# Loads of the mLSTM moved into the GLA's forward sweep, and tokens transposed ahead at two later stage starts

## The chip, the cores and the metric

The program runs on the 8 cores of one Trainium2 chip. Each core works alone on its own inputs: there are no collectives. Cores 2b and 2b+1 share batch element b; the odd one gets the tokens in reversed order, so that each core writes half of the output rows of its batch element. The metric is the device time of the slowest core in microseconds (us).

## The reference, cut to what matters

One layer of a diffusion backbone over 4096 latent tokens of width 1024 and 256 context tokens:

```python
mod = silu(c) @ w_ada + b_ada                      # six rows: sh1, sc1, g1, sh2, sc2, g2
u   = rms_norm(x) * (1 + sc1) + sh1                # same for the context, with c_ctx
p   = split(u @ w_in)    # GLA q k v gate lr | mLSTM q k v gate gates | two branch gates
o   = gla both ways over rows, from the context's final states (chunked scan)
h   = mlstm both ways over columns, the same way; q and k through a 3-tap conv and silu
y   = sig(p_a) * ((rms(o) * silu(p_g)) @ w_br_gla) + sig(p_b) * ((rms(h) * sig(p_o)) @ w_br_m)
x   = x + g1 * (y @ w_out)
x   = x + g2 * swiglu(rms_norm(x) * (1 + sc2) + sh2)
out = rms_norm(x)
```

## The kernel before, in words

It is written in plain engine programs: for each phase there is one function per engine (`on_sp`, `on_pool`, `on_pe`, `on_act`, `on_dve`) that issues that engine's instructions in a fixed order, with semaphore waits written by hand. A phase ends with a barrier of all engines (`phase_end`). There are four phases.

**`ada_phase`** computes the shift and scale rows. **`gla_phase`** has a backward sweep over 34 tiles of 128 tokens (norm, transposition through a DMA, projections, states; every normed tile is also stored to `u_scr` in DRAM) and a forward sweep of 16 steps, t = 0 to 15, over this core's own tokens. A forward step loads its saved tiles two steps ahead on SP (`load2`, L283 to L290), waits on SP for the step's output and stores it (L299, L300). POOL scales the state (`Sf`, L331) and multiplies the gate by the norm's weights (L336); PE runs scores, gate and outputs (L456, L470, L483 to L486) and the key-value product (L495); DVE updates the state (L723), from which POOL makes the next `Sf`. So POOL, PE and DVE form a loop from step to step.

**`mlstm_phase`** has a backward sweep over 17 tiles of 256 tokens, j = 0 (the context) to 16, and a forward sweep of 16 steps, L = 0 to 15. At its start SP loads the gates' inputs (`gl`, L899 to L903) and the norm's weights (L904), then the tokens of tiles 0, 1 and 2, and POOL loads all weights of the phase, cast from float32 (`wm` for keys, values and queries, L974, and `wmo` for the output gate, L976). The tokens of a tile come as DMA transposes from `u_scr`, in column order, two pieces for the context tile and up to six for the others (L912 to L920), into one of three buffers `uc`; tile j + 3 is loaded when tile j's values are done (L909). PE begins with `gates()` (L1059 to L1064), whose results go through ACT (L1243 to L1259), and then runs for each tile `keys` (L1076), `kv` (L1119), `queries` (L1086) and `values` (L1098). ACT and DVE do the conv's taps (L1267, L1356, L1358) out of the PSUM banks. Values and states of each tile go to DRAM (`v_scr`, `cb_scr`). Meanwhile POOL casts the weights of later phases from DRAM to DRAM, some with every tile (`casts`, L1033 and L1037; the first are held back by `mid`, a result of the gates), and after the last values it loads the branch gates' weights over `wm` (L1014).

The forward sweep reads values and states back from DRAM and the tokens as four transposes per step (`load2`, L943 to L945). PE's order in a step is `outs` (L1187 on), `kv2`, `scores`, one piece of the adaLN rows (`adaln`, L1224, whose weights `load_ada` brings through three buffers, L880), and `gate` (L1168). The first step's `scores`, `adaln` and `gate` stand ahead of `outs(0)`. `load_ada(n)` for n of 3 and more waits until the adaLN product two halves back is done.

**`tail`** has eight groups of 256 tokens, g = 0 to 7 (branch gates, two branch projections, output projection), then the feed-forward part. SP loads a group's tokens and both branches' outputs as three transposes (`loads`, L1600, L1603, L1606) into single buffers; the tokens of group g + 1 wait until group g's branch gates are done. Ahead of the loop SP issues `loads(0)`, 24 weight loads (L1640), three rows of the modulation (L1642), two loads of x (L1611) and 16 loads of the first feed-forward weights `wfa` (L1592).

The order of the work around the change is thus set by the engines' own programs and by two DMA queues: SP's, which is the hardware queue here, and POOL's, which does every load that casts.

Of the kernel before, what the change touches and what calls it, by code (L numbers as in the profile page):

```python
# [7 lines left out]
F32 = mybir.dt.float32  # L8
# [19 lines left out]
def build():  # L28
# [35 lines left out]
    with ExitStack() as st0:  # L64
# [121 lines left out]
        def gla_phase(st, SHSC, w, wg, wup, s_gw, wG, uT0, wm):  # L186
# [60 lines left out]
            def on_sp():  # L247
# [48 lines left out]
                for t in range(16):  # L296
                    if t + 2 < 16:
                        load2(t + 2)
                    sp.wait_ge(s["y"], t + 1)  # L299
                    sp.dma_start(out=ygla_scr[t * 128:(t + 1) * 128, :], in_=yb[t % 2]).then_inc(s_yst[t % 2], 16)  # L300
# [4 lines left out]
            def on_pool():  # L305
# [19 lines left out]
                for t in range(16):  # L325
# [10 lines left out]
                    pool.tensor_tensor(out=G[t % 2][:], in0=G[t % 2][:], in1=gnorm[:], op=ALU.mult).then_inc(s["gg"], 1)  # L336
                pool.wait_ge(s_wc, 24 * 16)
# [448 lines left out]


# [3 lines left out]
        def mlstm_phase(st, wm, wmo, uT0, sccs):  # L791
            mnorm = alloc(st, "mnorm", [128, D], F32)
            gl = alloc(st, "mgl", [128, 17, 2, 16], F32)
# [8 lines left out]
            uc = [alloc(st, "uc%d" % i, [128, 8, 288], BF16) for i in range(3)]  # L802
# [32 lines left out]
            s_gl, s_mn, s_wk, s_wv, s_wq = sem("m_gl_in"), sem("m_norm_in"), sem("m_wk_in"), sem("m_wv_in"), sem("m_wq_in")  # L835
# [4 lines left out]
            s_u = [sem("m_u_in%d" % i) for i in range(3)]  # L840
# [6 lines left out]
            ucv = u_scr[TC:TC + T, :].rearrange("(r c) d -> c r d", c=64)  # L847
# [50 lines left out]
            def on_sp():  # L898
                sp.dma_start(out=gl[:, 0, :, :], in_=g_scr[0:TC, :].rearrange("(t p) x -> p t x", p=128)).then_inc(s_gl, 16)  # L899
                gv = g_scr[TC:TC + T, :].rearrange("(r l k c) x -> c r l k x", l=16, k=2, c=2)  # L900
                for c2 in range(2):
                    for k_ in range(2):
                        sp.dma_start(out=gl[c2 * 64:(c2 + 1) * 64, 1:17, k_, :], in_=gv[c2][:, :, k_, :]).then_inc(s_gl, 16)  # L903
                sp.dma_start(out=mnorm[:], in_=vbc_d[0:1, 4096:5120].to_broadcast([128, 1024])).then_inc(s_mn, 16)  # L904

                def load(j):
                    b = j % 3
                    if j >= 3:
                        sp.wait_ge(s["vp"], 4 * (j - 2))  # L909
                    if j == 0:  # L910
                        for t in range(2):
                            sp.dma_start_transpose(out=uc[b][:, :, 16 + 128 * t:144 + 128 * t], in_=u_scr[t * 128:(t + 1) * 128, :]).then_inc(s_u[b], 16)  # L912
                        return
                    c0 = 4 * (16 - j)
                    if j < 16:
                        sp.dma_start_transpose(out=uc[b][:, :, 0:16], in_=ucv[c0 - 1][48:64, :]).then_inc(s_u[b], 16)
                    for c in range(4):
                        sp.dma_start_transpose(out=uc[b][:, :, 16 + 64 * c:80 + 64 * c], in_=ucv[c0 + c]).then_inc(s_u[b], 16)
                    if j > 1:
                        sp.dma_start_transpose(out=uc[b][:, :, 272:288], in_=ucv[c0 + 4][0:16, :]).then_inc(s_u[b], 16)  # L920

                for j in range(3):
                    load(j)
                for j in range(NJ):
                    if j >= 1:
# [3 lines left out]
                    if j + 3 < NJ:  # L929
                        load(j + 3)  # L930
                    if j >= 1:
# [4 lines left out]
                def load2(L):  # L936
                    b = L % 2
                    if L >= 2:
                        sp.wait_ge(s["op"], 2 * (L - 1))
                        sp.wait_ge(s["kv2"], min(2 * (L - 1), 30))  # L940
                        sp.wait_ge(s["den"], L - 1)
                    for c in range(4):
# [1084 lines left out]
```

## Time and profile before

| what | value |
|---|---|
| device time, median of 3 runs | 2044.43 us (lowest 2043.68) |
| the profiled execution's own device time | 2039.19 us |
| span of the profiled core (core 7, the slowest) | 2038.1 us |
| spans of the eight cores | 2009.1 to 2038.1 us |
| TensorE (PE) busy | 1706.5 us, 84% of the span |
| VectorE (DVE), ScalarE (ACT), GpSimd (POOL) busy | 45%, 36%, 27% |
| DMA moved | 269.67 MB, mean 132 GB/s |

All positions below are us from the span's start on core 7. A wait of an engine is the idle time ahead of an instruction, with what released it. The granted clock is a share of TensorE's full 2.4 GHz.

### The profile page before, as it was taken

How to read it: one execution, taken by the hardware profiler on the slowest of the kernel's cores; microseconds unless marked ns; L12 is line 12 of the kernel's file. 1: busy time of each engine (PE TensorE's matmuls, PEld its weight loads, DVE VectorE, ACT ScalarE, POOL GpSimd, SP SyncE). 2: the span in 40 equal slices, each digit the busy share in tenths (PEclk: the TensorE clock that was granted, in tenths of full speed). 3: DMA queues.
4: the chain of work that ended last, by engine and by line, in shares of the span. 5: the costliest groups of instructions: out<-in, count | busy, mean ns of one | idle time of the engine just before them, and what ended most of it. 6: DMA issues, size and time to landing. Idle time of an engine off the chain costs nothing. (4 is left out here: it accounts for less than half of the span.)

```text
span 2038.1 us, 37130 instructions; the slowest of 8 cores (2009.1 to 2038.1 us)
## 1 busy us (share of the span) xinstructions
PE 1706.5 (84%) x12470; PEld 1071.0 (53%) x12470; DVE 917.9 (45%) x1773; ACT 724.5 (36%) x1577; POOL 546.1 (27%) x589
## 2 busy tenths in 40 slices
PE   8488888886771398699399995699999999999998
PEld 3256666764550265466255554588875444444443
DVE  1355567664551165477256762144454232231313
ACT  0255566653662144355145553023231212121211
POOL 4122335453774021234356561001011000000000
PEclk9699999998996699899699997799999999999999
DMA  9657666566447989997875655745459521030201
GB/s 243 136 114 146 135 146 177 168 174 169 159 156 103 110 116 135 137 153 144 150 186 168 185 165 120 210 107 142 104 140 245 195 64 41 21 83 1 83 1 62
DMA packets 275585, 269.67 MB, mean 132 GB/s; under 512 B 181315, under 2 KB 207975, under 8 KB 274664
## 3 DMA queue, kind: packets, MB, share of 16 engines
q1 hardware_dynamic: 258888, 226.69, 42.9%
q0 software_dynamic: 16512, 40.61, 14.9%
q8 instruction: 104, 1.70, 0.4%
q14 instruction: 81, 0.66, 0.1%
HBM read 199.99 MB, written 91.52 MB: 143 GB/s over the span
## 5 line engine op out<-in xcount | busy, mean ns | idle before, releaser
L1753 PE MATMUL ps<-sb_u2T,sb_big 128*128 128x512 bf16 x768 | 166.4, 379 | 0.0
L1870 DVE TENSOR_TENSOR sb_ws<-sb_ws,ps 128x512 bf16<-128x512 f32 x88 | 60.3, 688 | 214.9 <-PE ps L1753 213.1
L1707 PE MATMUL ps<-sb_uT,sb_big 128*128 128x256 bf16 x1024 | 118.6, 280 | 41.1 <-DMA sb_uT<-u_scr 41.1
L312 POOL TENSOR_TENSOR sb_u<-sb_xt,sb_big 128x1024 bf16<-128x1024 f32 x34 | 79.9, 2350 | 263.1 <-DVE sb_xt L628 263.1
L1707 PEld LDWEIGHTS ps<-sb_uT,sb_big 128*128 128x128 bf16 x1024 | 102.6, 100 | 57.1 <-issue 41.4
L1798 ACT ACTIVATE sb_ws<-ps 128x512 f32<-128x512 f32 x88 | 52.2, 598 | 220.0 <-PE ps L1753 217.4
L1098 PE MATMUL ps<-sb_big,sb_uc 128*128 128x512 bf16 x544 | 122.2, 379 | 2.0 <-DVE sb_macc L1358 1.3
L1753 PEld LDWEIGHTS ps<-sb_u2T,sb_big 128*128 128x128 bf16 x768 | 75.2, 98 | 90.6
L1896 POOL TENSOR_TENSOR sb_ws<-sb_ws 128x1024 bf16<-128x1024 f32 x16 | 37.6, 2351 | 312.6 <-DVE sb_ws L1834 312.6
L1076 PE MATMUL ps<-sb_uc,sb_big 128*128 128x258 bf16 x544 | 73.8, 299 | 56.2 <-DMA sb_uc<-u_scr 56.2
L988 POOL TENSOR_SCALAR sb_cbo<-sb_mC,sb_mmid 128x256 bf16<-128x256 f32 x64 | 58.0, 915 | 230.6 <-DVE sb_mn L1378 101.3
L1764 PE MATMUL ps<-sb_wb,sb_ws 128*128 128x512 bf16 x512 | 115.7, 379 | 4.4 <-DVE sb_ws L1870 4.4
L1753 PE MATMUL ps<-sb_u2T,sb_wfa 128*128 128x512 bf16 x448 | 99.5, 383 | 5.5 <-DVE sb_ws L1823 3.6
L639 DVE TENSOR_TENSOR_SCAN sb_X<-sb_am,sb_spx 128x516 f32<-128x516 f32 x52 | 64.0, 1232 | 70.8 <-ACT sb_spx L538 69.8
L1076 PEld LDWEIGHTS ps<-sb_uc,sb_big 128*128 128x128 bf16 x544 | 57.0, 106 | 69.6 <-issue 56.9
L1356 DVE SCALAR_TENSOR_TENSOR sb_macc<-ps,sb_vpp,sb_macc 128x256 f32<-128x256 f32 (+1 forms) x132 | 54.9, 416 | 71.8 <-ACT sb_macc L1267 67.5
L1098 PEld LDWEIGHTS ps<-sb_big,sb_uc 128*128 128x128 bf16 x544 | 51.8, 98 | 65.2 <-issue 8.1
L1842 DVE TENSOR_TENSOR sb_ws<-ps,sb_ws 128x512 f32<-128x512 f32 x32 | 22.1, 692 | 140.7 <-PE ps L1707 140.7
L1764 PEld LDWEIGHTS ps<-sb_wb,sb_ws 128*128 128x128 bf16 x512 | 49.8, 98 | 65.7 <-issue 6.3
L1267 ACT ACTIVATE sb_macc<-ps,sb_vpp 128x256 f32<-128x256 f32 x68 | 38.1, 560 | 109.4 <-PE ps L1076 109.4
L1753 PEld LDWEIGHTS ps<-sb_u2T,sb_wfa 128*128 128x128 bf16 x448 | 43.8, 98 | 60.5 <-issue 9.2
L536 ACT ACTIVATE sb_spx<-ps 128x512 f32<-128x512 f32 x52 | 30.8, 592 | 122.4 <-PE ps L376 122.4
(243 smaller groups left out, 3694.6 us busy)
## 6 DMA issues: line engine op xcount, KB each, us to landing
sb_xs<-x SPq DMA_DIRECT2D x32, 512.0 KB, 4.8
wfi_bf<-w_ffn_in POOLq DMA_DIRECT2D x16, 704.0 KB, 17.8
sb_awa<-w_ada SPq DMA_DIRECT2D x22, 512.0 KB, 5.0
u_scr<-sb_u SPq DMA_DIRECT2D x34, 256.0 KB, 4.7
sb_wa<-w_ada SPq DMA_DIRECT2D x16, 512.0 KB, 18.6
sb_big<-w_in POOLq DMA_DIRECT2D x32, 256.0 KB, 23.4
st_scr<-sb_stash SPq DMA_DIRECT2D x16, 512.0 KB, 3.5
sb_xt<-st_scr SPq DMA_DIRECT2D x16, 512.0 KB, 3.4
```

The costliest lines, as they stand in the source:

```text
L312: pool.tensor_tensor(out=u[i % 3][:], in0=xt[i % 2][:], in1=SH[c_], op=ALU.add).then_inc(s["u"], 1)
L639: dve.tensor_tensor_scan(out=flat(X[d]), data0=flat(am), data1=flat(spx[d]), initial=0.0, op0=ALU.mult, op1=ALU.add).then_inc(s["X"], 1)
L988: pool.tensor_scalar(out=cbo[j % 2][:, h, :], in0=C[1][:, h, :], scalar1=mid[:, cc, 4 + h:5 + h], scalar2=None, op0=ALU.mult)
L1076: mm = pe.matmul(pb[:, 0:258], lhsT=wm[:, kc, K0 + h * 128:K0 + h * 128 + 128], rhs=u[:, kc, 15:273], start=(kc == 0), stop=(kc == 7))
L1098: mm = pe.matmul(pb[:, :], lhsT=u[:, kc, 16 + 128 * t:144 + 128 * t], rhs=wm[:, kc, V0 + half * 512:V0 + half * 512 + 512], start=(kc == 0 ...
L1267: act.activation(out=acc[n % 3][:, :], in_=ps[cbank[n]][:, 1:257], func=AF.Identity, scale=cwf(4 + ci, 1), bias=cbf(4 + ci)).then_inc(s["a ...
L1356: dve.scalar_tensor_tensor(out=a_, in0=x0, scalar=cwf(w, 0), in1=a_, op0=ALU.mult, op1=ALU.add).then_inc(s["tap1"], 1)
L1707: mm = pe.matmul(pb[:, cc * 256:(cc + 1) * 256], lhsT=w_[:, kc, c + cc * 128:c + cc * 128 + 128], rhs=rhs[:, kc, :], start=(kc == 0), stop ...
L1753: mm = pe.matmul(pb[:, :], lhsT=w_[:, kc, c:c + 128], rhs=u2T[q % 2][:, kc, :], start=(kc == 0), stop=(kc == 7))
L1764: mm = pe.matmul(pb[:, :], lhsT=hT[:, f, t * 128:(t + 1) * 128], rhs=wfo_of(f)[:, half * 512:(half + 1) * 512], start=(f == 0), stop=(f == ...
L1798: act.activation(out=sa[n % 2], in_=ps[bk["fa"][n]][:, :], func=AF.Silu).then_inc(s["sa"], 1)
L1870: dve.tensor_tensor(out=hT[:, f, :], in0=sa[n % 2], in1=ps[bk["fb"][n]][:, :], op=ALU.mult).then_inc(s["hT"], 1)
```

## The change

In the GLA's forward sweep, SP now also loads the mLSTM's gate inputs (steps 1 to 4) and transposes the tokens of the mLSTM's tiles 0, 1 and 2 (steps 6, 8 and 10), and POOL loads `wm` in 16 DMAs, one at the end of each step. `wmo` stays at the mLSTM's start. PE begins the mLSTM with the keys of tile 0 and runs the gates' products behind them, in other PSUM banks. In the mLSTM's backward sweep SP issues the first two adaLN loads and the output-gate tokens of steps 0 and 1 at tile 13; the values and states of tiles 15 and 16 are no longer stored and read back, since the forward steps 0 and 1 use them where they lie. In forward step 12 SP transposes the tail's first tokens. In the tail, `loads(0)` no longer has them, the modulation's rows are loaded behind `loads(1)`, and `wfa` is loaded in group 2 instead of ahead of the loop.

```diff
@@ gla_phase, on_sp, forward sweep
                     if t + 2 < 16:
                         load2(t + 2)
+                    if t == 1:
+                        sp.wait_ge(s_gst, 16)
+                        sp.dma_start(out=gl_m[:, 0, :, :], in_=g_scr[0:TC, :].rearrange("(t p) x -> p t x", p=128)).then_inc(s_gl, 16)
+                    if 1 <= t <= 4:
...
+                        sp.dma_start(out=gl_m[c2 * 64:(c2 + 1) * 64, 1:17, k_, :], in_=gv[c2][:, :, k_, :]).then_inc(s_gl, 16)
+                    if t in (6, 8, 10):
+                        tokens_c(uc, s_u, t // 2 - 3)
                     sp.wait_ge(s["y"], t + 1)
@@ gla_phase, on_pool, forward sweep
                     pool.tensor_tensor(out=G[t % 2][:], in0=G[t % 2][:], in1=gnorm[:], op=ALU.mult).then_inc(s["gg"], 1)
+                    if t == 0:
+                        pool.wait_ge(s["v"], 2 * NI)
+                    kc, c = t // 2, t % 2 * 1024
+                    pool.dma_start(out=wm[:, kc, c:c + 1024], in_=win_d[kc * 128:(kc + 1) * 128, 3104 + c:4128 + c]).then_inc(s_wkvq, 16)
@@ new, what load(j) of the mLSTM did
+        def tokens_c(uc, s_u, j):
+            b = j % 3
+            if j == 0:
+                for t in range(2):
+                    sp.dma_start_transpose(out=uc[b][:, :, 16 + 128 * t:144 + 128 * t], in_=u_scr[t * 128:(t + 1) * 128, :]).then_inc(s_u[b], 16)
+                return
+            c0 = 4 * (16 - j)
+            if j < 16:
+                sp.dma_start_transpose(out=uc[b][:, :, 0:16], in_=ucv[c0 - 1][48:64, :]).then_inc(s_u[b], 16)
+            for c in range(4):
+                sp.dma_start_transpose(out=uc[b][:, :, 16 + 64 * c:80 + 64 * c], in_=ucv[c0 + c]).then_inc(s_u[b], 16)
+            if j > 1:
+                sp.dma_start_transpose(out=uc[b][:, :, 272:288], in_=ucv[c0 + 4][0:16, :]).then_inc(s_u[b], 16)
@@ mlstm_phase, on_sp
-                for j in range(3):
-                    load(j)
                 for j in range(NJ):
-                    if j >= 1:
+                    if j == 13:
+                        load_ada(0)
+                        load_ada(1)
+                    if 1 <= j <= 14:
...
                     if j + 3 < NJ:
-                        load(j + 3)
-                    if j >= 1:
+                        sp.wait_ge(s["vp"], 4 * (j + 1))
+                        tokens_c(uc, s_u, j + 3)
+                    if j == 13:
+                        tokens2(0)
+                        tokens2(1)
+                    if 1 <= j <= 14:
                         sp.wait_ge(s["cb"], j)
...
-                load_ada(0)
-                load_ada(1)
...
-                for L in range(2):
-                    load2(L)
+                load2(2)
+                load2(3)
                 sp.wait_ge(s["kv"], len(upd))
                 load_ada(2)
                 for L in range(16):
...
                     if L + 2 < 16:
+                        tokens2(L + 2)
+                    if 4 <= L + 2 < 16:
                         load2(L + 2)
+                    if L == 12:
+                        sp.dma_start_transpose(out=uT0[:], in_=u_scr[TC:TC + 256, :]).then_inc(s_uT, 16)
@@ mlstm_phase, on_pool
-                for c, n, sm in ((K0, 512, s_wk), (V0, 1024, s_wv), (Q0, 512, s_wq)):
-                    for kc in range(8):
-                        pool.dma_start(out=wm[:, kc, c:c + n], in_=win_d[kc * 128:(kc + 1) * 128, 3104 + c:3104 + c + n]).then_inc(sm, 16)
@@ mlstm_phase, on_pe (the gates' products and copies move from banks 0, 1, 2 to 5, 6, 7)
-                gates()
-                pe.wait_ge(s["ekl"], 1)
-                pe.wait_ge(s["iq"], 1)
-                pe.wait_ge(s["totS"], 1)
-                pe.wait_ge(s_wk, 128)
+                pe.wait_ge(s_wkvq, 256)
                 for j in range(NJ):
                     keys(j)
+                    if j == 0:
+                        gates()
+                    if j == 1:
+                        pe.wait_ge(s["ekl"], 1)
+                        pe.wait_ge(s["iq"], 1)
+                        pe.wait_ge(s["totS"], 1)
...
+                    if L == 0:
+                        pe.wait_ge(s_wo, 128)
@@ tail, on_sp
                     if g:
                         sp.wait_ge(s["gt"], 8 * g)
-                    sp.dma_start_transpose(out=uTt, in_=u_scr[TC + g * 256:TC + (g + 1) * 256, :]).then_inc(s_uT, 16)
+                        sp.dma_start_transpose(out=uTt, in_=u_scr[TC + g * 256:TC + (g + 1) * 256, :]).then_inc(s_uT, 16)
...
-                for n, dst in enumerate((G1, SH2, SC2)):
-                    sp.dma_start(out=dst, in_=mod_scr[n:n + 1, :].to_broadcast([128, D])).then_inc(s_rows, 16)
                 load_x(0)
                 load_x(1)
-                load_fi(wfa, 0, 0, 7, s_wfa)
...
-                    if g:
+                    if g == 0:
+                        for n, dst in enumerate((G1, SH2, SC2)):
+                            sp.dma_start(out=dst, in_=mod_scr[n:n + 1, :].to_broadcast([128, D])).then_inc(s_rows, 16)
+                    else:
                         stores(g - 1)
+                    if g == 2:
+                        load_fi(wfa, 0, 0, 7, s_wfa)
```

## Rows read from the trace of the kernel before

**Rows 1.** Waits of PE in the whole span: us in total, times, longest.

```profile
PE ps L1076 <- DMA sb_uc<-u_scr: 56.2, 4, 30.9
PE ps L1707 <- DMA sb_uT<-u_scr: 41.1, 2, 20.9
PE ps L1224 <- DMA sb_awa<-w_ada: 31.2, 3, 30.4
```

**Rows 2.** Timeline of PE around the mLSTM's start: start, us, what [idle before, releaser].

```profile
619.16 0.27 PE L486 MATMUL ps<-sb_u,sb_wT 128*128 128x256 bf16 x1
...
663.13 1.94 PE L1059 MATMUL ps<-sb_msp,sb_cst 128*128 128x68 f32 x8 [43.70 <-ACT sb_msp L1245]
...
697.78 5.81 PE L1076 MATMUL ps<-sb_uc,sb_big 128*128 128x258 bf16 x32 [30.85 <-DMA sb_uc<-u_scr]
...
710.79 3.76 PE L1076 MATMUL ps<-sb_uc,sb_big 128*128 128x258 bf16 x32
```

**Rows 3.** Timeline of SP and ACT in the same stretch (SPq: an issue).

```profile
628.71 0.38 SPq L899 DMA_DIRECT2D sb_mgl<-g_scr  x1
...
647.16 20.80 SPq L912 DMA_TRANSPOSE sb_uc<-u_scr  x2
...
660.55 1.28 ACT L1243 ACT_TABLE_LOAD   x1 [37.38 <-DMA sb_mgl<-g_scr]
...
668.61 0.25 ACT L1259 ACTIVATE sb_iq<-ps 128x128 f32<-128x128 f32 x1
```

**Rows 4.** DMA queues and issues from 628 to 698: MB, share; KB, us to landing.

```profile
q0 software_dynamic: 4896, 7.74, 81.0%
...
sb_big<-w_in POOLq DMA_DIRECT2D x16, 256.0 KB, 23.2
```

**Rows 5.** Timeline of SP, the whole pieces of one tile's tokens, undisturbed.

```profile
711.74 5.10 SPq L918 DMA_TRANSPOSE sb_uc<-u_scr  x4
```

**Rows 6.** Timeline of POOL: a DMA issue (GLA backward), a state's scaling (GLA forward).

```profile
319.25 0.57 POOL L316 DMA_DIRECT2D wbr_bf<-w_out  x1
...
613.65 3.62 POOL L331 TENSOR_SCALAR sb_Sf<-sb_S,sb_decF 128x256 bf16<-128x256 f32 x4 [1.36 <-DVE sb_S L723]
```

**Rows 7.** Waits of SP's queue from 480 to 625: us in total, times, longest.

```profile
SPq L299 <- DVE sb_uT L736: 63.8, 15, 7.8
```

**Rows 8.** DMA queue in the GLA's forward sweep, 480 to 628: packets, MB, share.

```profile
q1 hardware_dynamic: 13716, 21.73, 44.6%
```

**Rows 9.** Windows, 700 to 740: busy times, granted clock, DMA share, GB/s.

```profile
700.00:740.00 40.00, 36.39 (x287) 25.06 (x286) 25.19 (x54) 17.84 (x40) 5.56 (x8) 0.93 0.48 86
```

**Rows 10.** Timeline of DVE, then of PE, at the mLSTM's forward start.

```profile
994.93 1.22 DVE L1381 TENSOR_TENSOR sb_mkk<-ps,sb_ekl 128x1024 bf16<-128x1024 bf16 x1
...
1021.03 3.63 PE L1168 MATMUL ps<-sb_big,sb_uo 128*128 128x512 bf16 x16
...
1034.93 3.63 PE L1168 MATMUL ps<-sb_big,sb_uo 128*128 128x512 bf16 x16
```

**Rows 11.** DMA issues of adaLN weights: all of the page, then those of 985 to 1020.

```profile
sb_awa<-w_ada SPq DMA_DIRECT2D x22, 512.0 KB, 5.0
...
sb_awa<-w_ada SPq DMA_DIRECT2D x1, 512.0 KB, 33.1
```

**Rows 12.** Timeline of SP at the tail's start.

```profile
1251.20 2.25 SPq L1600 DMA_TRANSPOSE sb_uT<-u_scr  x1
...
1273.70 1.69 SPq L1642 DMA_DIRECT2D sb_ws<-mod_scr  x3
...
1277.08 18.29 SPq L1592 DMA_DIRECT2D sb_wfa<-wfi_bf  x16
...
1295.49 9.28 SPq L1600 DMA_TRANSPOSE sb_uT<-u_scr  x1
```

**Rows 13.** Timeline of PE at the tail's start.

```profile
1256.38 16.82 PE L1707 MATMUL ps<-sb_uT,sb_big 128*128 128x256 bf16 x128 [20.88 <-DMA sb_uT<-u_scr]
...
1307.38 16.92 PE L1707 MATMUL ps<-sb_uT,sb_big 128*128 128x256 bf16 x128 [20.20 <-DMA sb_uT<-u_scr]
```

More of the change, by code:

```diff
@@ L898, in on_sp @@
             def on_sp():
[L899 to L903, printed above, removed]
-                sp.dma_start(out=mnorm[:], in_=vbc_d[0:1, 4096:5120].to_broadcast([128, 1024])).then_inc(s_mn, 16)
@@ L922, in on_sp, with tokens2, load2 @@
-                for j in range(3):
-                    load(j)
+                sp.dma_start(out=mnorm[:], in_=vbc_d[0:1, 4096:5120].to_broadcast([128, 1024])).then_inc(s_mn, 16)
+                def tokens2(L):
+                    if L >= 2:
+                        sp.wait_ge(s["op"], 2 * (L - 1))
+                    for c in range(4):
+                        sp.dma_start_transpose(out=uo[L % 2][:, :, 32 * c:32 * c + 32], in_=ucv[4 * L + c][0:32, :]).then_inc(s_uo[L % 2], 16)
+                def load2(L):
+                    b = L % 2
+                    if L >= 4:
+                        sp.wait_ge(s["kv2"], min(2 * (L - 1), 30))
+                        sp.wait_ge(s["den"], L - 1)
+                    sp.dma_start(out=vin[b][:], in_=vsv[L]).then_inc(s_vin[b], 16)
+                    sp.dma_start(out=flat(cbi[b]), in_=cb_scr[L]).then_inc(s_cbi[b], 16)
@@ L1188, in outs @@
                             for t in range(2):
[L1189 removed]
+                                pe.matmul(o, lhsT=wT[d][t][:, h, :], rhs=vals(L)[:, t, h * 256:h * 256 + 256], start=False, stop=(t == 1))
                             o = ps[5][:, 4 * d + h:4 * d + h + 1]
@@ L1258, in on_act @@
                 act.wait_ge(s["relq"], 1)
-                act.activation(out=iq[:].rearrange("p c x -> p (c x)"), in_=ps[2][:, 0:128], func=AF.Exp, scale=1.0).then_inc(s["iq"], 1)
+                act.activation(out=iq[:].rearrange("p c x -> p (c x)"), in_=ps[7][:, 0:128], func=AF.Exp, scale=1.0).then_inc(s["iq"], 1)
                 def conv_a(j, ci):
@@ L1524, in mlstm_phase, with tail @@
             on_sp(); on_pool(); on_pe(); on_act(); on_dve()
-        def tail(st, wm, wmo, uT0):
+        def tail(st, wm, wmo, uT0, s_uT):
             wb2 = alloc(st, "wb2", [128, 8, 2048], BF16)
@@ L1924, in build @@
             with ExitStack() as stu:
+                uc = [alloc(stu, "uc%d" % i, [128, 8, 288], BF16) for i in range(3)]
+                gl_m = alloc(stu, "mgl", [128, 17, 2, 16], F32)
+                s_u, s_gl, s_wkvq = [psem("m_u_in%d" % i) for i in range(3)], psem("m_gl_in"), psem("m_wkvq_in")
                 with ExitStack() as stg:
```

80 lines of the change are left out of this document (27 added, 53 removed).

## The prediction

> **What bounds the kernel now.** PE is the busiest engine, so I read its waits over the whole span first. Besides many short ones that belong to the sweeps' loops, they name three sources that the change touches: tokens of the mLSTM, tokens of the tail, adaLN weights [rows 1]. PE's timeline then shows where the long ones lie. At the mLSTM's start PE does nothing from 619.16 to 697.78 but the gates' products: 43.70 of waiting for ACT, 30.85 for the first tile [rows 2]. The timeline of SP and ACT shows why: the phase's first issue is at 628.71, ACT's gate chain waits 37.38 for its inputs, and two token transposes take SP 20.80 [rows 3]. In that stretch POOL's queue alone holds 81.0% of the DMA engines for 7.74 MB, and a weight load lands 23.2 after its issue [rows 4]. So this start is bound by DMA, with PE idle behind it. The second idle stretch is the mLSTM's forward start, where PE waits 30.4 for the first adaLN weights [rows 1]; at that time such a load takes 33.1 to land, against 5.0 in the median of the kernel [rows 11]. The third is the tail: PE waits 20.88 for its first tokens and 20.20 for those of group 1 [rows 13], which SP issues only at 1295.49, behind 16 loads that take it 18.29 [rows 12]. After each of these stretches PE is the engine that sets the pace to the end, so what they lose comes off the time, less what is lost elsewhere.
>
> **The change part by part.** The sum is made on the profiled execution, 2039.19; the median of the runs is 5.2 above it, and I add that at the end.
>
> *The mLSTM's start.* Keys of tile 0 need tokens, weights and two memsets; with the first two there, PE can begin at about 629.2 (an estimate: half a microsecond for the memsets behind the first issue at 628.71). That is 68.6 ahead of 697.78 [rows 2, 3]. The gates' chain now lies behind the keys: from PE's first product at 663.13 to ACT's last result it takes 5.7 (668.61 + 0.25 - 663.13) [rows 2, 3], and the conv's taps of tile 0 are queued behind it on ACT, the values' banks behind the taps. Part may be hidden beside the keys (5.81), so it costs 0 to 5.7; I take 5.7, since ACT works in order. Gain 62.9, at most 68.6.
>
> *The weights, on POOL.* Sixteen DMAs are put into a loop in which POOL's scaling of the state has the step's start. An issue takes POOL 0.57, and it is idle for 1.36 ahead of each scaling [rows 6], so the issue is covered; without cover it would be 16 x 0.57 = 9. The last DMA is issued at the end of step 15, a little after PE's last product at 619.16; by the median of 512 KB loads it lands in 5.0 [rows 11], ahead of 629. By the price under load, 23.2 [rows 4], it would land at 642 or later: the third rival below.
>
> *The tokens, on SP.* The three tiles are 2, 5 and 6 transposes. Undisturbed, one takes SP 5.10/4 = 1.28 [rows 5], so 2.6, 6.4 and 7.7 in their steps. SP is idle for 63.8/15 = 4.25 in each step while it waits for the output [rows 7]. The second and third tile exceed that by 2.1 and 3.4, and behind them are queued the store of the step's output and the load for two steps later; PE waits for the latter. The five gate loads are single issues inside the same idle time. I take 3 lost; bounds 0, as the next wait of SP takes up more, and 122, if each transpose costs what the two at the start of the mLSTM cost, 20.80/2 = 10.4: 13 x 10.4 - 3 x 4.25. The DMA engines have room: SP's queue holds 44.6% of this sweep's 148 us [rows 8], the weights (16 x 256 KB, 4.2 MB, at 0.81 x 70/7.74 = 7.3 us per MB [rows 4]) add 31 us, or 21%. So I am near the low end. For the range I allow 10.
>
> *The mLSTM's backward sweep.* What stays at its start, the output gate's weights (8 x 256 KB, 2.1 MB) and the first cast (2 x 704 KB, 1.4 MB), ran ahead of the sweep and now runs beside it: 3.5 x 7.3 = 26 us of all DMA engines. The first 40 us of the sweep had a DMA share of 0.48 [rows 9], so 20.8 free. About 6 are not covered, and the tiles' tokens are late next: three waits of 25.3 in total are there already (56.2 less 30.9 [rows 1]). I take 6, bounds 0 and 26. At tile 13 SP gets eight more transposes (10.2) and two loads; behind them stands the store of tile 13's states, whose buffer POOL needs again only two tiles later, and SP has nothing to do for the last two tiles. That I cost at nothing.
>
> *The mLSTM's forward start.* The first outputs now need what DVE makes of the scores. DVE is done at 994.93 + 1.22 = 996.15, and half a microsecond more goes to the first adaLN row, so 996.7; they ran at 1021.03 + 3.63 = 1024.66 [rows 10]. Gain at most 27.9. Then PE's second adaLN product is late next. The second half of its weights is issued only when the first product is half done, at about 987, beside the 8 loads of the branch gates that POOL issues at the sweep's end as before. PE wants them some 8 after the first outputs (1034.93 less about 2 for the product, less 1024.66 [rows 10]), at about 1005. Landing in 5.0 costs nothing, in 33.1 it is 1020 and costs 15 [rows 11]. I take 5, nearer to the low end, because the 33.1 were measured behind a store of values and one of states that are gone. Gain 23, bounds 13 and 28. The Trainium skill, page "DMA: Bandwidth & Descriptors", section "Queues, rings and completion order", says that each DMA engine goes round its queues packet by packet; by that rule the loads of POOL's queue keep slowing SP's until they are through, and the sum would come out 10 higher; the trace agrees so far as the 33.1 was seen while those loads ran [rows 11].
>
> *The tail.* The first tokens are there, so PE starts at about 1251.3, when SP's first issue is at 1251.20, not at 1256.38: 5.1. Group 0 takes 30.8 (1256.38 to 1307.38 less 20.20) [rows 13], to 1282.1. SP reaches the tokens of group 1 without the first transpose (2.25), the modulation's rows (1.69) and `wfa`: at 1277.08 - 3.94 = 1273.1 instead of 1295.49 [rows 12]. They landed 11.9 after their issue, so now at 1285.0 at the latest by that price; in 9 or less they cost nothing. The branch weights are issued 2.3 earlier, PE wants them 5.1 earlier, which can take up the same 2.9. Group 1 begins at 1285 for 1307.38: gain 22.4, bounds 16 and 26. `wfa` (18.29 of SP) now stands ahead of the tokens of group 4; a group is at least 30.8 of PE's work, which covers it, and were that not so it would cost a few us once. The rows of the modulation are wanted a whole group later.
>
> **Sum:** 62.9 - 3 - 6 + 23 + 22.4 = 99.3; 2039.19 - 99.3 = 1939.9, and with the 5.2 of the median 1945.
>
> **The rivals.**
> - *The DMA engines give it back in the backward sweep* (12%). For it speaks the share of POOL's queue [rows 4] and the waits that are there already; against it the free half of the sweep's start [rows 9]. If all 26 come out as waits: 1965. If they also double the 25.3 that are there: 1990.
> - *Feeding stays late at the two later starts* (10%): adaLN weights at 33.1 and both tail waits at their bounds: 10 + 6 more, 1961.
> - *The last weights land late* (7%): at 23.2 from 619.5 PE starts at 643, not 629: 1959. The change then does not do at the mLSTM's start all that it says.
> - *SP stalls in the GLA's forward sweep, and the kernel gets slower* (3%). Place: the queue of steps 6, 8 and 10, in which the loads of the coming steps stand behind the transposes. At 10.4 each [rows 3] it costs 122 instead of 3: 2064. It decides from the point at which 13 transposes less 12.75 eat 102, 8.8 each; from 12.0 each it is slower by 2%. Against it: 10.4 was seen with POOL's queue full, here it holds one load per step.
> - *No loss anywhere* (10%): 68.6 + 27.9 + 26 = 122.5, so 1922.
>
> **How the numbers follow.** My forecast has 58%, its own range is 1932 to 1960, from the bounds of the single terms. The range of 1920 to 1985 takes in all but the slower case and the worst of the backward sweep. Two per cent, about what a measurement of this kernel can tell from no change, are 41: faster by that means below 2003. All cases but the stalled queue lie there; I give 0.94, leave 0.04 for a loss of 60 or more that stays within two per cent, and 0.02 for slower.
>
> **What the new profile would show.** The first keys within a microsecond of the mLSTM's first issue, at a position near 632, with no wait for `uc` or weights ahead of them; the gates' products behind them. The forward sweep of the GLA as long as before within 5. The waits for `uc` in the backward sweep near 30 in total. The first outputs of the mLSTM's forward sweep some 12 behind the last values, and ahead of the second ones a wait for adaLN weights of 0 to 15. In the tail, no wait for the first tokens and one below 4 for those of group 1. Wrong it would be if PE waited in the GLA's forward sweep for its loads, if the waits of the backward sweep grew by more than 26, or if the first keys waited for weights.

## The result, and the profile after

| | before | after |
|---|---|---|
| runs of the first measurement that are compared, us | 2044.43, 2043.68 | 1963.18, 1950.77 |
| ratio, 95% interval | | 0.9574 [0.9443, 0.9705] |
| ratio when measured again | | 0.9562 [0.9494, 0.9629] |
| profiled execution: device time, span of core 7 (the slowest in both) | 2039.19, 2038.1 | 1963.18, 1962.1 |
| profiled execution: mean of the eight spans | 2025.7 | 1925.4 |

In half of the runs of either kernel in the first measurement the four cores of one die ran at a lower granted clock and the time was longer (so the median over all four runs of after is 2058.26); here and below only the other runs are compared.

The change makes the kernel 4.3% faster. I forecast 1945; the five runs of the two measurements (1963.18, 1950.77, 1941.17, 1960.11, 1950.2) have a mean of 1953. In the first profiled execution the eight cores gained 100.3 in the mean (forecast 99.3), the slowest only 76.0; in the second, which took 1941.17, the slowest gained 98.0. Cut by PE's instructions into stages, each from the first or last product of its line, in us:

| stage | before, mean | after, mean | difference | core 7 | forecast |
|---|---|---|---|---|---|
| GLA forward sweep | 133.3 | 134.3 | +1.0 | +0.4 | +3 |
| GLA's last product to the mLSTM's first keys | 83.2 | 9.8 | -73.4 | -68.5 | -68.6 |
| backward sweep, first keys to last values | 272.7 | 290.6 | +17.9 | +40.8 | +5.7 + 6 |
| last values to first outputs | 41.2 | 17.7 | -23.5 | -24.8 | -27.9 |
| mLSTM's outputs | 210.0 | 211.3 | +1.3 | +2.9 | +5 |
| last outputs to the tail's first product | 21.3 | 16.1 | -5.2 | -5.0 | -5.1 |
| branch part of the tail | 288.8 | 270.5 | -18.3 | -22.4 | -17.3 |

The forecast's gain of 23 at the forward start is made up of two rows, -27.9 and +5. The row that went astray is the backward sweep. By core it took 278.0, 299.8, 302.6, 272.5, 281.9, 289.5, 275.3 and 324.9 us after, against 262.1 to 287.2 before.

PE's timeline on core 7 at the start of the mLSTM (start, us, what, idle before and its releaser), which answers to [rows 2]:

```profile
620.36 0.27 PE L501 MATMUL ps<-sb_u,sb_wT 128*128 128x256 bf16 x1
630.51 5.35 PE L1094 MATMUL ps<-sb_uc,sb_big 128*128 128x258 bf16 x32 [9.88 <-DVE sb_uc L1348]
635.70 1.00 PE L1077 MATMUL ps<-sb_msp,sb_cst 128*128 128x68 f32 x8
...
648.02 3.76 PE L1094 MATMUL ps<-sb_uc,sb_big 128*128 128x258 bf16 x32
```

The keys start at 630.51, released by a memset of DVE and by no DMA; the gates' products stand behind them. From the first keys to those of tile 1 it is 17.5, against 13.0 before [rows 2]: with the gates in it the first tile takes 4.5 more. What PE waits for in the whole span (us, times, longest), answering to [rows 1]:

```profile
PE ps L1094 <- DMA sb_uc<-u_scr: 46.6, 3, 25.7
PE ps L1102 <- issue: 10.7, 1, 10.7
PE ps L1187 <- DVE sb_mwT L1445: 6.2, 1, 6.2
PE ps L1244 <- DMA sb_mv<-w_ada: 2.3, 1, 2.3
PE ps L1729 <- DMA sb_uT<-u_scr: 1.1, 1, 1.1
```

The wait of 30.9 for the first tile is gone, yet the wait for the mLSTM's tokens is still 46.6. It now lies inside the sweep. Nor is it all. On core 7 the waits of PE in the sweep, taken together, grew from 30.3 to 67.5. In the mean of the eight cores those for tokens grew from 14.2 to 21.5 (15.9 in the second execution of the change), those for which the profile shows no releaser ("issue") from 0.3 to 3.9 (4.2), and the others from 7.3 to 10.8 (9.9). The second line above, 10.7, is a wait without a releaser. It falls into the middle of the queries' products; from 766 to 778 the DMA queue for instructions (packets, MB, share) carried one packet, which ended at 775.94:

```profile
777.25 0.29 PE L1102 MATMUL ps<-sb_uc,sb_big 128*128 128x136 bf16 x1 [10.71 <-issue]
```

```profile
q8 instruction: 1, 0.02, 0.5%
```

In six of the eight such waits above 0.7 on the eight cores a packet of that queue ended 1.3 to 1.6 before PE went on. So PE probably waited there for its own instructions; no run shows it by itself.

SP's timeline shows what makes the tokens late (SPq: an issue):

```profile
650.18 31.73 SPq L814 DMA_TRANSPOSE sb_uc<-u_scr  x4
...
689.72 22.87 SPq L814 DMA_TRANSPOSE sb_uc<-u_scr  x4
```

The four whole pieces of a tile hold SP for 31.73 and 22.87, against the 5.10 of [rows 5]. The windows of the sweep (window, length, busy us of PE, PEld, DVE, ACT and POOL, granted clock, DMA share, GB/s) name the resource:

```profile
630.00:680.00 50.00, 43.13 (x324) 29.48 (x325) 30.64 (x72) 24.88 (x58) 13.70 (x21) 0.93 1.09 106
680.00:730.00 50.00, 24.29 (x198) 16.94 (x197) 15.53 (x34) 11.46 (x27) 6.13 (x11) 0.73 1.15 102
730.00:780.00 50.00, 35.82 (x272) 22.72 (x270) 26.26 (x66) 18.33 (x46) 9.69 (x14) 0.84 1.23 126
780.00:830.00 50.00, 36.87 (x275) 23.46 (x273) 23.65 (x53) 16.04 (x38) 9.69 (x14) 0.91 1.21 110
830.00:886.00 56.00, 47.68 (x385) 32.80 (x386) 32.37 (x77) 23.44 (x56) 20.56 (x31) 0.89 0.95 165
```

The DMA share is above 1 for 200 us (by my reading, packets of the two queues overlap on an engine), where it was 0.48 at the sweep's start before [rows 9], and while it is above 1 less is moved: 102 to 126 GB/s, against 165 at 0.95. PE is busy for only half of 680 to 730.

### The profile page after: what moved, and what is told of

Read it like the earlier page. It is cut to its first block and busy times, and to the rows that moved or that the text cites. A ratio compares the mean times of both kernels' runs of the same rounds, so it can differ in the third digit from the quotient of the medians.

```text
span 1962.1 us, 37101 instructions; the slowest of 8 cores (1904.1 to 1962.1 us)
## 1 busy us (share of the span) xinstructions
PE 1698.5 (87%) x12470; PEld 1063.1 (54%) x12470; DVE 918.1 (47%) x1773; ACT 724.5 (37%) x1577; POOL 541.7 (28%) x581
## 5 line engine op out<-in xcount | busy, mean ns | idle before, releaser
L1112 PE MATMUL ps<-sb_big,sb_uc 128*128 128x512 bf16 x544 | 126.6, 389 | 7.3 <-DVE sb_macc L1378 6.7
L1094 PE MATMUL ps<-sb_uc,sb_big 128*128 128x258 bf16 x544 | 70.9, 291 | 56.5 <-DMA sb_uc<-u_scr 46.6
L1112 PEld LDWEIGHTS ps<-sb_big,sb_uc 128*128 128x128 bf16 x544 | 52.9, 100 | 73.8 <-issue 19.9
L1795 ACT ACTIVATE sb_ws<-sb_ws 128x1024 f32<-128x1024 f32 x16 | 16.9, 1059 | 154.0 <-DVE sb_ws L1848 148.2
```

The source lines that it names most:

```text
L1094: mm = pe.matmul(pb[:, 0:258], lhsT=wm[:, kc, K0 + h * 128:K0 + h * 128 + 128], rhs=u[:, kc, 15:273], start=(kc == 0), stop=(kc == 7))
L1112: mm = pe.matmul(pb[:, :], lhsT=u[:, kc, 16 + 128 * t:144 + 128 * t], rhs=wm[:, kc, V0 + half * 512:V0 + half * 512 + 512], start=(kc == 0 ...
```

## The experiments

All stages below are means over the eight cores of one profiled execution. The changed kernel itself gave 290.6 and then 284.2 for the backward sweep, so differences below about 10 in one execution are not told apart. The variants of which one run is compared took 1941 to 1966 and the change itself 1941 to 1963, so those times say little by themselves, and the stages are compared.

**The changed kernel again**, unedited.

> The changed kernel once more. Measured is above all the mLSTM's backward sweep (first keys to last values) on each core: 290.5 us in the mean of the eight cores and 324.9 on the slowest in the profile of after, 272.7 and 287.2 before. If the slow core 7 was chance, the mean falls towards 280 and the longest under 300, and the kernel is near 0.950 of before. If the loads of POOL's queue beside the sweep cause it, the mean stays between 285 and 296 with other cores late than before, the longest above 305, and the time is 0.955 to 0.965 of before.

Measured: ratio 0.9562 [0.9494, 0.9629]; start 9.8 in both, sweep 284.2 in the mean and 296.2 on its slowest core. What the sweep costs is there again, but on other cores and in other amounts: which core loses most changes from one execution to the next. The result lies between the two theories: the mean is just under the 285 of the loads, the slowest core under the 300 of chance, and the ratio within that of the loads.

**The output gate's weights from tile 9 on.**

```diff
-                for kc in range(8):                      # ahead of the sweep
-                    pool.dma_start(out=wmo[:, kc, :], ...).then_inc(s_wo, 16)
+                    if j >= 9:                           # in tile j, behind casts(j)
+                        kc = j - 9
+                        pool.dma_start(out=wmo[:, kc, :], ...).then_inc(s_wo, 16)
```

> The 8 loads of the output gate's weights leave the mLSTM's start; one goes behind the casts of each of tiles 9 to 16. Theory A (what stands in POOL's queue while tiles 3 and 4 are being transposed makes SP late): the wait for tile 3 goes, the sweep's mean falls by 8 to 15 us from 290. Theory B (the volume that the DMA engines move in the sweep sets it, wherever it stands): the mean stays within 4 of after's.

Measured: one run of 1950.88; sweep 290.7. Taking these 2.1 MB from the sweep's start shows no difference.

**The first casts two tiles later.**

```diff
-                    casts(j)
+                    if j >= 3:
+                        casts(j - 2)
+                    if j >= 15:
+                        casts(j)
```

> The casts of the feed-forward weights begin at tile 3 instead of tile 1, each two tiles later, and the last two tiles take two portions each; the output gate's weights stay at the start. Theory A: tiles 3 and 4 come without waits, later ones wait as before the change, the mean falls by 5 to 15 us. Theory B: the same volume in a shorter stretch, the mean stays or grows by up to 5.

Measured: 1955.76; sweep 288.5, outputs 222.1 instead of 211.3. In the sweep the place of the early casts shows no difference either, so neither part of the collision at the very start costs the time by itself.

**Fewer casts, and even.** The output gate's weights as above; one cast of the first feed-forward weights per tile over tiles 1 to 16 instead of two over tiles 1 to 8; the second feed-forward weights (`wfo`) in the forward sweep.

```diff
             def casts(j):
-                if j <= 8:
-                    r = slice((j - 1) * 128, j * 128)
-                    for half in range(2): ...            # two pieces of wfi
-                else: ...                                # two or three pieces of wfo
+                r = slice((j - 1) // 2 * 128, (j + 1) // 2 * 128)
+                c = slice((j - 1) % 2 * DFF, ((j - 1) % 2 + 1) * DFF)
+                pool.dma_start(out=wfi_bf[r, c], ...)    # one piece of wfi
+            def casts_o(L): ...                          # two pieces of wfo, steps 1 to 11
```

> POOL's loads are spread: one cast of 704 KB with every tile instead of two with each of the first eight, the output gate's weights one with each of tiles 9 to 16, and the 22 casts of the last weights two with each of forward steps 1 to 11. Theory A: waits for tokens nearly gone, the sweep's mean 262 to 270 and the longest under 280, the forward sweep at most 8 longer; the time 30 to 45 us below after, 0.935 to 0.945 of before. Theory B: the sweep gains only what the 5.8 MB moved out of it are worth, some 10 to 15, and the forward sweep loses as much, so the time stays within 10 of after.

Measured: runs of 1921.1 and 1920.74. The sweep takes 256.4, and 254.2 to 257.7 on every core: PE never waits for tokens, the waits without a releaser are gone too, the others are 7.8 in the mean, and 256 is its own pace. Of that gain of 28 to 34 the forward sweep gives back 10 (outputs 220.8). So the loss in the sweep came from POOL's loads beside it, all of it, and even the kernel before, at 272.7 and without the gates' products in its sweep, carried at least 16 of it. Two things were changed at once here, the amount and the evenness; the next four runs take them apart.

**Even, with the whole amount:** one piece of `wfi` and one or two of `wfo` per tile over tiles 1 to 16; with the output gate's weights at the start, and then with these from tile 9 on too.

```diff
+                r = slice((j - 1) // 2 * 128, (j + 1) // 2 * 128)
+                c = slice((j - 1) % 2 * DFF, ((j - 1) % 2 + 1) * DFF)
+                pool.dma_start(out=wfi_bf[r, c], ...)
+                for n in range((j - 1) * 22 // 16, j * 22 // 16): ...   # wfo
```

> All 38 casts stay in the backward sweep, but evenly: with every tile one of 704 KB and one or two of 256 KB, instead of two large ones with each of the first eight tiles and two or three small ones with the others; the output gate's weights stay at the start. The volume of the sweep is that of after. If the volume sets the waits, the sweep's mean (first keys to last values) stays at 284 to 291 us; if the bunching in the first eight tiles does, it falls to 255 to 268 as in the spread kernel.

> The casts of both feed-forward weights are laid evenly over tiles 1 to 16 and the output gate's weights come at tiles 9 to 16: POOL's queue carries as much in the mLSTM's backward sweep as in the changed kernel (19.4 MB), but nothing of it in bunches and nothing at its start. Theory of volume: both queues want 255 us of all DMA engines at the prices of the quiet variant (23.4 MB at 5.35 us per MB, 19.4 at 6.7), as much as the 256 of PE's own work, so the sweep cannot reach its floor: 270 to 290 us in the mean of the cores, the wait for tokens in its second half. Theory of bunching: 256 to 262.

Measured: 1941.66 with a sweep of 279.8, and 1952.35 with one of 292.9. Evenness alone does not help: the theory of bunching had said 255 to 268 for the first, that of volume 284 to 291. SP's timeline of the second, core 7, shows where it breaks:

```profile
654.85 5.09 SPq L814 DMA_TRANSPOSE sb_uc<-u_scr  x4
...
735.58 10.90 SPq L814 DMA_TRANSPOSE sb_uc<-u_scr  x4
...
783.51 24.93 SPq L814 DMA_TRANSPOSE sb_uc<-u_scr  x4
...
849.14 28.13 SPq L814 DMA_TRANSPOSE sb_uc<-u_scr  x4
```

By and large the price rises until a tile is late, at 783.51; then it falls back to 5.08 (at 812.55) and rises again to 28.13, as from a queue that is never quite worked off.

**Bunched, with the smaller amount:** `wfo` in the forward sweep, `wfi` two pieces per tile as in the change; with the output gate's weights at the start, and then from tile 9 on.

```diff
                 if j <= 8: ...                           # two pieces of wfi, as before
-                else: ...                                # wfo
+            def casts_o(L): ...                          # two pieces of wfo, steps 1 to 11
```

> The large casts stay two with each of the first eight tiles, the output gate's weights stay at the start, and the 22 small casts go to the forward sweep, two with each of steps 1 to 11: the sweep's POOL volume is 5.8 MB less, the bunching the same. If the volume sets the waits, the sweep falls to 255 to 270; if the bunching does, it stays at 280 to 291, since the first eight tiles are as before.

> The casts of the second feed-forward weights go to the mLSTM's forward sweep and the output gate's weights to tiles 9 to 16, but the first feed-forward weights keep two casts per tile over tiles 1 to 8: the volume of the quiet variant (13 MB), in the bunches of the changed kernel. Theory of volume: 256 to 262 us for the backward sweep. Theory of bunching: 272 to 285, with the wait for tokens in its first third and SP's transposes at 20 us or more for four pieces. If both are needed: about 262 to 272.

Measured: 1947.58 with a sweep of 283.7, and one run of 1941.44 with 278.4. The theory of volume said 256 to 262 for the second one and falls as the only cause; the theory of bunching said 256 to 262 for `even_late` and falls as well. SP's timeline of the second, core 4:

```profile
722.02 25.55 SPq L814 DMA_TRANSPOSE sb_uc<-u_scr  x4
...
772.58 20.45 SPq L814 DMA_TRANSPOSE sb_uc<-u_scr  x4
...
855.01 5.21 SPq L814 DMA_TRANSPOSE sb_uc<-u_scr  x4
```

Here it breaks where two pieces come with each tile, up to about 760 to 800, and the rest of the sweep is quiet. If both are needed I had expected 262 to 272. Four of the variants have the output gate's weights from tile 9 on and make a full square: the sweep takes 290.7 with the whole amount in bunches, 292.9 with the whole amount laid evenly, 278.4 with the smaller amount in bunches, and 256.4 with the smaller amount laid evenly. Either mended alone leaves a loss of 22 to 37 over that floor.

**The weights at the mLSTM's start again** (the 16 loads ahead of those of the output gate), **and the tokens of tiles 0 to 2 there again**, each alone.

```diff
-                    pool.dma_start(out=wm[:, kc, c:c + 1024], ...)       # in the GLA's steps
+                for c in (0, 1024): for kc in range(8): ...              # at the mLSTM's start
```
```diff
-                    if t in (6, 8, 10):                                  # in the GLA's steps
-                        tokens_c(uc, s_u, t // 2 - 3)
+                for j in range(3):                                       # at the mLSTM's start
+                    tokens_c(uc, s_u, j)
```

> The 16 loads of the mLSTM's first weights go back to the mLSTM's start; tokens and gates stay in the GLA's forward sweep. My reading of the start: these loads are on the path of the first keys; at 7.3 us per MB, 4.2 MB take 31 us, so the first keys begin 33 to 40 behind the GLA's last product instead of 9.8, and the output gate's weights and the casts follow them, so the sweep is no shorter. Rival: the tokens alone held the start; then it stays under 15.

> The tokens of tiles 0, 1 and 2 are transposed at the mLSTM's start again, the weights stay in the GLA's forward sweep. The start of the mLSTM (last product of the GLA to first keys) goes from 9.8 to 13 to 22 us: two transposes at the quiet price of 1.3 each to issue, some 5 to land, or up to the 20.8 they took beside POOL's loads. The weights then carry most of what the start gained by themselves, and the tokens little; the backward sweep 285 to 300, as the transposes of tiles 1 and 2 now run beside POOL's loads. The rival: tokens and weights are worth the same, start above 35.

| | start | sweep | mean of the spans | time |
|---|---|---|---|---|
| the change (two executions) | 9.8, 9.7 | 290.6, 284.2 | 1925.4, 1921.8 | 1963.18, 1941.17 |
| weights back | 46.9 | 274.8 | 1948.3 | 1966.3 |
| tokens back | 30.1 | 275.6 | 1934.6 | 1949.0 |
| before | 83.2 | 272.7 | 2025.7 | 2039.19 |

PE's waits name the two (the first line is of the kernel with the weights back, core 0, the second of that with the tokens back, core 4):

```profile
PE ps L1093 <- DMA sb_big<-w_in: 49.7, 1, 49.7
```

```profile
PE ps L1094 <- DMA sb_uc<-u_scr: 54.3, 3, 30.4
```

At the start the weights are worth 37 and the tokens 20, more than the 13 to 22 less 9.8 that I had expected for the tokens; the other 16 of the 73 no run takes apart. Of the tokens' price the trace shows the reason: beside the output gate's weights the first tile kept PE waiting for 30.4 (its longest wait) even with the other weights gone. In the time, less is left of each: 23 to 27 and 9 to 13 in the mean of the spans, as the sweep behind a later start is 9 to 16 shorter. That is the gain being given back. My reading, which no run shows by itself, is that the loads of POOL's queue have less time ahead of the tiles when PE starts earlier.

**Even, and `wfo` in the tail** (the quiet variant)**:** as `spread`, but with `wfo` cast beside the tail's groups instead of beside the forward sweep.

```diff
-                pool.wait_ge(s_wc, 38 * 16)
+                pool.wait_ge(s_wc, 16 * 16)
+                    if i < 11: ...                       # tail, POOL: two pieces of wfo per u2 tile
+                sp.wait_ge(s_wfoc, 22 * 16)              # tail, SP: ahead of the loads of wfo
```

> As the spread kernel (one large cast with every tile, the output gate's weights with tiles 9 to 16), but the 22 small casts go to the tail's groups, two behind each of POOL's first 11 additions there. If what the forward sweep lost in the spread kernel (220.8 against 211.3) came from these casts, it is back at 210 to 213, the tail's group part grows by at most 3, and the time is 1908 to 1916 with the before at 2040, 0.936 to 0.940. If it came from elsewhere, the forward sweep stays near 220 and the time near 1921.

Measured: 1909.76 median (1905.33 to 1911.03), ratio to before 0.9377 [0.933, 0.9423], faster than the change. The sweep takes 256.8 and the outputs 214.1 instead of 220.8, so most of what `spread` gave back is kept. The branch part is 273.8 against 270.5 in the change, but `spread` has 273.9, so these casts cost nothing there. SP and the windows in the sweep, core 0:

```profile
649.15 5.21 SPq L814 DMA_TRANSPOSE sb_uc<-u_scr  x4
...
671.07 5.21 SPq L814 DMA_TRANSPOSE sb_uc<-u_scr  x4
```

```profile
630.00:680.00 50.00, 43.65 (x320) 29.72 (x319) 29.53 (x68) 23.53 (x57) 8.10 (x11) 0.89 0.35 79
680.00:730.00 50.00, 48.98 (x407) 33.32 (x405) 34.44 (x80) 24.77 (x59) 14.11 (x21) 1.00 0.81 138
730.00:780.00 50.00, 49.72 (x429) 34.24 (x427) 37.43 (x92) 26.32 (x64) 14.80 (x21) 1.00 0.98 153
780.00:830.00 50.00, 49.42 (x403) 32.95 (x401) 34.74 (x82) 24.80 (x62) 18.30 (x27) 1.00 0.98 152
830.00:886.00 56.00, 55.60 (x463) 37.47 (x460) 40.67 (x100) 29.83 (x72) 18.46 (x26) 1.00 0.95 175
```

No window goes above 0.98, and PE is busy for 49 of 50 us from 680 on.

**The output gate of step 0 first:** the same kernel, with PE's `gate(0)` ahead of `adaln(0)` and `scores(0)` (and the order in which the PSUM banks are given back changed to fit).

```diff
-                scores(0)
-                adaln(0)
-                gate(0)
+                gate(0)
+                adaln(0)
+                scores(0)
```

> The quietest variant (even first casts, second casts in the tail) with the gate's product of step 0 ahead of its adaLN product and scores. Theory: the first outputs of the mLSTM's forward sweep wait for the gate, which waits for a PSUM bank that DVE's masks of the scores give back; with the gate first, last values to first outputs goes from 18.1 to 11 to 14 us, and the time 4 to 7 below the variant without it (1909.8): 1903 to 1906. The rival: the first outputs wait for DVE's products of the scores anyway, which now come later by the gate and the adaLN product (3.6 + 2): 18 or more, 1908 to 1915.

Measured: 1910.7, ratio 0.9383 [0.9325, 0.9441]: no gain over 1909.76. PE's timeline on core 0, and then on core 2:

```profile
893.86 3.61 PE L1181 MATMUL ps<-sb_big,sb_uo 128*128 128x512 bf16 x16 [1.80 <-DVE sb_mv L1412]
...
907.06 0.37 PE L1201 MATMUL ps<-sb_Cfb,sb_mqT 128*128 128x256 bf16 x1 [5.04 <-DVE sb_macc L1501]
```

```profile
900.53 5.95 PE L1181 MATMUL ps<-sb_big,sb_uo 128*128 128x512 bf16 x16 [5.37 <-DMA sb_big<-w_in]
```

The gate no longer waits for the masks. The outputs now wait for DVE, 5.04 on core 0, and last for the adaLN row, which stands behind the masks there. Last values to first outputs goes from 18.1 to 15.0 on six cores, and to 19.5 and 19.9 on the two where the gate's own weights, which this variant loads late, are not there. So neither the 11 to 14 of the theory nor the 18 of the rival: 3 us on six cores, none on the slowest.

## Why the prediction was right or wrong

**The start of the mLSTM: right.** The first keys stand at 630.51 (forecast 629 to 632), the weights were there when PE came (their loads landed after a median of 6.7, for the 5.0 taken from SP's loads), and the gates cost 4.5 of the 0 to 5.7 allowed. The rival that the last weights land late did not occur.

**The GLA's forward sweep: right.** +1.0 for a forecast of +3. POOL's queue held 20.3% of the DMA engines there, for 21% worked out. The stalled queue of SP, the slower rival, did not occur: the longest token issue was 6.46 for two pieces.

**The backward sweep: wrong, and this is the step that failed.** The term was 6, with bounds of 0 and 26. Without the 4.5 of the gates it was 13.4 in the mean, and 36.3 on core 7, beyond the upper bound. In the second execution it was 7.0 in the mean, near the 6, but the slowest sweep was still 296.2 against 287.2 before. The mechanism was the right one, and the first rival had it (26, and more if the waits that are there double: 1965 to 1990, which without the 5.2 of the median is 1960 to 1985; the profiled execution took 1963.18). What was mis-sized is the cover. I set 26 us of DMA work against the free half of the sweep's first 40 us [rows 9] and took the rest of the sweep for free. I also put what SP gets beside the sweep at nothing, and its queue carried 2.4 MB more there. The queues of the kernel before, over its whole sweep (packets, MB, share of 16 engines), would have told otherwise; behind them those of after (630 to 955, core 7), and of the variant with `wfo` in the tail (630 to 886, core 0):

```profile
q1 hardware_dynamic: 41865, 21.01, 47.8%
q0 software_dynamic: 2727, 15.89, 40.4%
```

```profile
q1 hardware_dynamic: 42425, 23.42, 59.0%
q0 software_dynamic: 4160, 19.40, 45.6%
```

```profile
q1 hardware_dynamic: 41677, 22.47, 46.9%
q0 software_dynamic: 3232, 13.01, 34.2%
```

Before, 0.882 of 288 us (697 to 985) was 254 us of all DMA engines, as much as the 256 that PE needs for the sweep. Against PE's pace there was no free time in the sweep as a whole: by that sum, an estimate, 26 more make 280, where the cores then took 272.5 to 324.9. The price was not constant either. SP's queue took 120 us for its 22.47 MB in the quiet variant (0.469 x 256), 5.3 us per MB, and 192 us for 23.42 MB after (0.590 x 325), 8.2 per MB: SP's transfers, mostly the same transposes, got dearer by half while more of POOL's loads stood beside them.

**The forward start: near in size, with two errors that partly cancel.** The forecast gain of 23 was 27.9 at the first outputs less 5 for the second adaLN weights. It measured 24.8 less 2.9 on core 7, and 23.5 less 1.3 in the mean. The last values, before and then after, end at 981.87 and 955.38:

```profile
974.57 7.30 PE L1098 MATMUL ps<-sb_big,sb_uc 128*128 128x512 bf16 x32
```

```profile
948.07 7.31 PE L1112 MATMUL ps<-sb_big,sb_uc 128*128 128x512 bf16 x32
...
967.65 5.65 PE L1187 MATMUL ps<-sb_big,sb_uo 128*128 128x512 bf16 x16 [6.17 <-DVE sb_mwT L1445]
973.13 0.27 PE L1207 MATMUL ps<-sb_Cfb,sb_mqT 128*128 128x256 bf16 x1
...
980.02 1.89 PE L1244 MATMUL ps<-sb_mv,sb_sccs 128*1 128x256 f32 x8
...
1162.96 3.55 PE L1244 MATMUL ps<-sb_mv,sb_sccs 128*1 128x256 f32 x8 [2.25 <-DMA sb_mv<-w_ada]
```

So the 996.7 of the forecast lies 14.8 behind the last values (the "some 12" is a slip). What DVE does for the outputs ended 14.6 behind them after, as forecast; the outputs came 17.8 behind.

```profile
969.54 0.40 DVE L1507 TENSOR_TENSOR sb_macc<-ps,sb_msp 1x256 f32<-1x256 f32 x1
```

The 3 between are `gate(0)`, which the sum left out: it needs a PSUM bank that the masks give back, so its 5.65 come behind them. With the gate moved ahead the outputs came 15.0 behind on six cores. The other error is the wait of 5 for the second adaLN weights. There was none: the product at 980.02 runs without a wait, although two such loads took a median of 20.1 to land there. The wait of 2.3 for adaLN weights in PE's list lies at 1162.96, near the end of the forward sweep. Ahead of the masks POOL issues eight loads and scales the state, before and after the change alike:

```profile
955.94 4.34 POOL L1032 DMA_DIRECT2D sb_big<-w_in  x8 [2.78 <-PE ps L1112]
960.24 3.66 POOL L1016 TENSOR_SCALAR sb_Cfb<-sb_mC,sb_mmid 128x256 bf16<-128x256 f32 x4
...
963.99 2.32 POOL L1027 TENSOR_TENSOR sb_me<-sb_cst,sb_ek 128x256 f32<-128x256 f32 x4
```

Moving the eight issues behind the state and the masks was not tried. The rule that I had weighed there with a sum 10 higher, the Trainium skill's "DMA: Bandwidth & Descriptors", section "Queues, rings and completion order" (an engine goes round its queues packet by packet), does not show in PE's waits at this place. The trace is in keeping with it in the sweep: from 628 to 700 the token transposes landed after a median of 27.7 beside POOL's queue in the changed kernel, and of 2.8 in the variant with `wfo` in the tail, whose POOL queue carries half as much there (2.64 MB for 5.25).

```profile
sb_uc<-u_scr SPq DMA_TRANSPOSE x9, 27.7
```

```profile
sb_uc<-u_scr SPq DMA_TRANSPOSE x19, 2.8
```

**The tail: right.** The first product stands 16.1 behind the last outputs on every core, 5.2 earlier (forecast 5.1), with no wait for tokens, and group 1 waits 1.1 where up to 2.9 were allowed. PE on core 7, answering to [rows 13] (PEq: its sequencer, at the phase's end):

```profile
1202.79 16.33 PE L1729 MATMUL ps<-sb_uT,sb_big 128*128 128x256 bf16 x128 [15.83 <-PEq L78]
...
1234.18 14.13 PE L1729 MATMUL ps<-sb_uT,sb_big 128*128 128x256 bf16 x128 [1.09 <-DMA sb_uT<-u_scr]
```

**The sum.** It agrees with the mean of the cores in the first execution (99.3 and 100.3) partly by luck: the start lasted longer in the mean of the cores before (83.2) than on core 7, whose rows I had read (78.4), so it gained more, and the sweep lost more. The metric is the slowest core, and a stage that is short of DMA makes the cores differ: 272.5 to 324.9 in one execution, against 254.2 to 257.7 where it is not. A forecast by one core and one mean does not contain that. The slowest core gained 76.0 in one execution and 98.0, nearly the forecast, in the other, and nothing in the sum says which.

What stays open: why the transposes get dearer as the queues fill, which core it hits, and how much of the loss comes by late instructions. The runs show that it takes an excess of POOL's loads, by amount or in bunches, and not what on the DMA engines causes it. The parts of the change at the forward start and in the tail were not taken back one by one; what they are worth is read from the profile.

## What to carry to other kernels

Before work is moved beside a stage, add up the DMA engines' time over the whole of that stage, both queues, and set it against the stage's own pace on the bounding engine; a free window at its start says little. What an earlier start gains is partly given back when the next stage is fed by loads that have then less time, so the loads that nobody needs soon must be moved out or thinned in the same edit: here that took the ratio from 0.956 to 0.938. Where a stage is short of DMA, expect the cores to part (272.5 to 324.9), and the slowest sets the time.

## What the runs showed of the hardware that was not expected

- With the DMA share at 1.09 to 1.23 the engines moved 102 to 126 GB/s; in the quiet variant they moved 138 to 175 at 0.81 to 0.98. POOL's part of the bytes in the sweep differs (19.40 of 42.82 MB, and 13.01 of 35.48), so how much of the fall comes from the mix is not shown.
- SP was held by four pieces of token transposes for 5.21 to 11.11 in the quiet sweep and for up to 31.73 in the full one. What SP has to issue behind them is late by as much: on core 7 POOL stood idle for 37.08 until, at 718.38, a store of states had landed that SP could issue only at 715.08.
- On core 7 PE stood idle for 25.71 ahead of the keys at 708.66. From 680 to 730 the granted clock was 0.73 in the mean, that is the lower of its two levels, 1.2 GHz, for about 27 of the 50 us; in the same window of the variant with `wfo` in the tail PE was busy for 48.98 and the clock was 1.00. The keys at 708.66 took 5.52, the next ones, at 724.66, 3.76.
- In the full sweep PE stood still for up to 10.7 (20.4 in the variant with the output gate's weights late) in the middle of a group of products with no releaser in the profile, and mostly a packet of the instruction queue ended 1.3 to 1.6 before it went on; with fewer and even casts (`spread`) none of these waits is above 0.2.
